# Orders of loop and prologue changed in a decoder trunk kernel, and prologue weights moved in pairs of chunks

### What does this kernel compute?

```python
h = rmsnorm(x, norm1_g)
proj = h @ w_in                                  # 1024 x (512 a, 512 q, 512 k, 512 v, 256 p)
y_a = chunked_sgu(a_in, sgu_norm_g, sgu_w, sgu_b)    # gelu, per-head norm, causal 128-chunks
y_b = stick_breaking_attention(q, k, v)              # 8 heads x 64
y_c = causal_pool_mixer(p_in, pool_w, pool_scale)    # trailing windows 2/4/8/16 minus the token
x = x + rmsnorm_per_head(concat(y_a, y_b, y_c)) @ w_o
h = rmsnorm(x, norm2_g)
x = x + conv_gated_ffn(h, w_up, conv_w, conv_b, w_down)
return rmsnorm(x, final_g)

# stick breaking, for keys s < t:
log_a = log_sigmoid(z) + (reverse exclusive cumsum of log_sigmoid(-z))
out = exp(log_a) @ v
```

### What does the change do?

The diff does five things. The weights lie in memory in pairs of chunks, and one DMA moves a pair (512 KB) into two neighbouring places of the ring, so the ring has three places of a pair. In the prologue, the two sums of squares on TensorE (`sum_x`) and the transposition behind the first stand later among the projections, and the calls of the other engines are reordered to match. In the loop, ScalarE calls `high_v` ahead of the gates, and VectorE calls `scale_k` and `low_v` ahead of the addition and the scan of the step. GpSimd's seven window additions are spread over steps 0, 1 and 2 where they all stood in step 0, and `subtract_token` stands in step 3 where it stood in step 1. The order of SyncE's last prologue loads changes too.

```diff
--- before.py
+++ after.py
@@ -375,7 +375,7 @@
         wide_bc = [y_acc] + proj
 
 
-        g_loaded, gains_loaded, at_loaded, w_loaded = sem("g_loaded"), sem("gains_loaded"), sem("at_loaded"), sems("w_loaded", WRING)
+        g_loaded, gains_loaded, at_loaded, w_loaded = sem("g_loaded"), sem("gains_loaded"), sem("at_loaded"), sems("w_loaded", WRING // 2)
         xr_loaded = sems("xr_loaded", 2)
 
         table_ready, const_zero, const_ready, comb_ready, carry_ready, index_ready = (
@@ -591,9 +591,12 @@
                 sp.dma_start(m["x_tok"][:], io["x_tokens"][X, b]).then_inc(tok_loaded, 16)
 
             def load_w(w):
+                pair, slot = w // 2, w % WRING
+                if w % 2:
+                    return
                 if w >= WRING:
-                    sp.wait_ge(w_split, w - WRING + 1)
-                sp.dma_start(m["w_raw"][:, w % WRING], io["w_first"][w]).then_inc(w_loaded[w % WRING], 16)
+                    sp.wait_ge(w_split, w - WRING + 2)
+                sp.dma_start(m["w_raw"][:, slot:slot + 2].rearrange("p a n -> p (a n)"), io["w_first"][pair]).then_inc(w_loaded[pair % (WRING // 2)], 16)
 
             def move_k(J):
 
@@ -640,12 +643,12 @@
                 load_w(W_V + 2 * half + 1)
             load_w(W_V + 4)
             load_w(W_V + 5)
+            load_x(NT - 2, 0)
+            load_x(NT - 2, 1)
             move_k(0)
             load_w(W_V + 6)
+            move_k(1)
             load_w(W_V + 7)
-            load_x(NT - 2, 0)
-            load_x(NT - 2, 1)
-            move_k(1)
             load_x(NT - 2, 2)
             load_x(NT - 2, 3)
             load_tokens(NT - 2, 0)
@@ -832,14 +835,15 @@
                 (two(window[hi, 1]), own_cols(sum8[hi], 0), own_cols(sum8[hi], 8)),
             ]
 
-            def add_windows():
-                for n, (out, a, b) in enumerate(window_steps):
+            def add_windows(steps):
+                for n in steps:
+                    out, a, b = window_steps[n]
                     if n:
                         pool.wait_ge(window_step, n)
                     else:
                         pool.wait_ge(taken, 2)
                     pool.tensor_tensor(out, a, b, ALU.add).then_inc(window_step, 1)
-                pool.wait_ge(window_step, len(window_steps))
+                pool.wait_ge(window_step, steps.stop)
 
             def subtract_token():
 
@@ -871,17 +875,17 @@
             for q in range(XQ):
                 low_x(NT - 1, q)
             inverse_rms(NT - 1)
-            low_x(X_PREV, 0)
-            low_x(X_PREV, 1)
+            for q in range(XQ):
+                low_x(X_PREV, q)
             low_k(0)
-            low_x(X_PREV, 2)
-            low_x(X_PREV, 3)
+            low_k(1)
             inverse_rms(X_PREV)
-            low_k(1)
-            for q in range(XQ):
-                low_x(NT - 2, q)
+            low_x(NT - 2, 0)
+            low_x(NT - 2, 1)
             bring_carry(0)
             bring_carry(1)
+            low_x(NT - 2, 2)
+            low_x(NT - 2, 3)
 
             for n in range(NU + AV_LAG):
                 J = job_before(n)
@@ -898,10 +902,14 @@
                     inverse_rms(X)
                 if n == 0:
                     inverse_rms(NT - 2)
-                    add_windows()
-                if n == 1:
+                    add_windows(range(0, 3))
+                if n == 2:
+                    pool.wait_ge(pow_done, place_of(NT - 3) + 1)
+                    add_windows(range(5, 7))
+                if n == 3:
                     subtract_token()
                 if n == 1:
+                    add_windows(range(3, 5))
                     pool.wait_ge(v_mean, 1)
                     pool.tensor_tensor(m["v_stat"][:, 2], m["v_stat"][:, 1], m["minus_half"][:, 0:16], ALU.pow).then_inc(v_pow, 1)
                 if n == FIRST[1] + 3:
@@ -957,7 +965,7 @@
         def _(act):
             def high_w(w):
 
-                act.wait_ge(w_loaded[w % WRING], 16 * (w // WRING + 1))
+                act.wait_ge(w_loaded[w // 2 % (WRING // 2)], 16 * (w // WRING + 1))
                 if w == W_CTX:
                     act.wait_ge(q_done, 1)
                 if w == W_K:
@@ -1089,18 +1097,23 @@
             high_q(1)
             for w in range(W_K, W_K + 4):
                 high_w(w)
-            keep_rms(NT - 1)
             for w in range(W_K + 4, W_V):
                 high_w(w)
             for q in range(XQ):
                 high_x(X_PREV, q)
                 square_x(X_PREV, q)
+            high_w(W_V)
+            high_w(W_V + 1)
+            keep_rms(NT - 1)
+            high_w(W_V + 2)
             high_k(0)
-            for w in range(W_V, W_END):
+            high_w(W_V + 3)
+            high_w(W_V + 4)
+            high_k(1)
+            for w in range(W_V + 5, W_END):
                 high_w(w)
             high_x(NT - 2, 0)
             high_x(NT - 2, 1)
-            high_k(1)
             high_x(NT - 2, 2)
             high_x(NT - 2, 3)
             high_v(2)
@@ -1142,17 +1155,16 @@
                 act.activation(m["y_hi"][:, c], m["y_t"][:, c], ACT.Copy, scale=m["g_mix"][:, c:c + 1]).then_inc(y_high, 1)
 
             for n in range(NU + AV_LAG):
+                J = job_before(n)
+                if J is not None and v_job(J):
+                    high_v(J)
                 if n < NU:
                     gates(n)
                 X, s = x_step(n)
                 if n == 2:
                     keep_rms(NT - 2)
-                J = job_before(n)
-                if J is not None:
-                    if k_job(J):
-                        high_k(J)
-                    else:
-                        high_v(J)
+                if J is not None and k_job(J):
+                    high_k(J)
                 step = last_step(n)
                 if step in (9, 10):
                     copy_b(step - 9)
@@ -1454,17 +1466,17 @@
             low_w(W_CTX + 3)
             low_q(0)
             low_q(1)
+            take("u", 1)
+            for w in range(W_K, W_K + 4):
+                low_w(w)
             fold_squares(NT - 1)
-            take("u", 1)
-            low_w(W_K)
-            low_w(W_K + 1)
+            take("v", 0)
+            low_w(W_K + 4)
+            low_w(W_K + 5)
             mean_rms(NT - 1)
-            low_w(W_K + 2)
+            low_w(W_K + 6)
             spread_rms(NT - 1)
-            low_w(W_K + 3)
-            take("v", 0)
-            for w in range(W_K + 4, W_V):
-                low_w(w)
+            low_w(W_K + 7)
             dve.wait_ge(const_ready, 5)
             dve.wait_ge(const_zero, 3)
             for half in range(2):
@@ -1480,16 +1492,16 @@
                 src = m["q_t"][:, :, a].rearrange("p h (b t) -> p h b t", b=NBLK)[:, :, :, 0:HALO]
                 dve.tensor_copy(dst, src.bitcast(F32)).then_inc(q_halo_ready, 1)
             mark_queries(NT - 1)
+            low_w(W_V)
             scale_k(0)
+            low_w(W_V + 1)
+            scale_k(1)
+            low_w(W_V + 2)
+            low_w(W_V + 3)
             fold_squares(X_PREV)
-            for w in range(W_V, W_V + 4):
+            for w in range(W_V + 4, W_END):
                 low_w(w)
             mean_rms(X_PREV)
-            low_w(W_V + 4)
-            low_w(W_V + 5)
-            scale_k(1)
-            low_w(W_V + 6)
-            low_w(W_V + 7)
             take("v", 1)
             low_v(2)
 
@@ -1563,6 +1575,12 @@
                 if n == 1:
                     spread_rms(NT - 2)
                 sums = sums_of(n - AV_LAG) if n >= AV_LAG else []
+                J = job_before(n)
+                if J is not None:
+                    if k_job(J):
+                        scale_k(J)
+                    else:
+                        low_v(J)
                 if sums:
                     add_y(sums[0])
                 if n < NU:
@@ -1571,12 +1589,6 @@
                         weigh(n)
                     if n == LAST[T] and T:
                         mark_queries(T - 1)
-                J = job_before(n)
-                if J is not None:
-                    if k_job(J):
-                        scale_k(J)
-                    else:
-                        low_v(J)
                 if TURN_LAG <= n < NU + TURN_LAG:
                     low_att(n - TURN_LAG)
                 if len(sums) > 1:
@@ -1907,8 +1919,6 @@
                     pe.wait_ge(w_split, W_CTX + k // 2 + 1)
                     if j:
                         pe.wait_ge(xlo_done, 2 * XQ + k // KQ + 1)
-                    elif k == 5:
-                        sum_x(NT - 1)
                     for b in range(2):
                         mm = split_products(pe, out[:, b * 256:(b + 1) * 256], [(*v_tokens(2 * j + b, k), m["wc_hi"][:, k], m["wc_lo"][:, k])],
                                             first=k == b == 0, last=k == KD - 1 and b == 1)
@@ -1931,14 +1941,15 @@
                         if k == KD - 1 and j % 2:
                             mm.then_inc(job_done, 1)
 
```

(12 more changed lines are left out.)

### Where does the old version spend its time?

The page is one execution under the profiler, slowest core; times in us unless marked ns, Lnnn a source line. Parts: engine busy times, 40 slices in busy tenths (PEclk is TensorE's granted clock), DMA queues, the critical chain, the costliest instruction groups (busy, mean ns, idle before and its releaser), DMA issues.

```text
span 633.4 us, 11203 instructions; the slowest of 8 cores (619.1 to 633.4 us)
## 1 busy us (share of the span) xinstructions
PE 572.6 (90%) x4164; PEld 540.9 (85%) x4164; DVE 394.0 (62%) x676; ACT 315.8 (50%) x594; POOL 298.0 (47%) x319
## 2 busy tenths in 40 slices
PE   6888488869798998989999899998999999999995
PEld 5888477759697987979989787898899999999995
DVE  3685815565657466885666688676666776664442
ACT  5572437234334353555534565364766667534440
POOL 5431434833214142664735456565598889800000
PEclk9897799969799998999999999699999999999998
DMA  6756554332515134141302232375377676316501
GB/s 172 211 179 198 165 138 130 91 99 64 137 51 118 65 80 121 53 116 51 84 35 50 51 135 68 100 257 169 124 258 227 187 228 184 142 36 200 186 38 67
DMA packets 37190, 80.21 MB, mean 127 GB/s; under 512 B 6800, under 2 KB 15376, under 8 KB 37008
## 3 DMA queue, kind: packets, MB, share of 16 engines
q1 hardware_dynamic: 37136, 79.49, 42.4%
HBM read 68.45 MB, written 1.05 MB: 110 GB/s over the span
## 4 chain that ended last, share of the span: by engine, by line
PE 40%; issue 19%; POOL 17%; DVE 8%; DMA 7%; ACT 6%; SPq 1%; POOLq 0%; DVEq 0%; ACTq 0%
POOL gate L814 6%; PE turned L212 5%; PE turned L213 5%; PE turned L214 5%; PE proj L212 4%; PE proj L213 4%; PE proj L214 4%; POOL x_lo L764 3%; PE z L212 3%; DMA w_raw<-in_w_first 3%; PE z L213 2%; PE z L214 2%; PE z L1830 2%; POOL k_tmp L790 1%; DMA k_t<-k_tmp 1%
## 5 line engine op out<-in xcount | busy, mean ns | idle before, releaser
L936 POOL TENSOR_TENSOR up_lo<-up_raw,up_hi 128x1024 fp32r<-128x1024 f32 x28 | 68.2, 2446 | 20.6 <-ACT up_hi L1204 20.3
L212 PE MATMUL proj<-x_hi,wk_hi 128*128 128x256 f32 x256 | 75.2, 294 | 2.8 <-DVE v_t L1335 2.4
L213 PE MATMUL proj<-x_lo,wk_hi 128*128 128x256 f32 x256 | 73.2, 286 | 0.0
L214 PE MATMUL proj<-x_hi,wk_lo 128*128 128x256 f32 x256 | 73.1, 286 | 0.0
L808 POOL COPY carry<-keep 128x2 f32<-128x2 f32 (+1 forms) x56 | 12.7, 228 | 113.1 <-DVE keep L1366 63.3
L764 POOL TENSOR_TENSOR x_lo<-x_raw,x_hi 128x512 fp32r<-128x512 f32 x36 | 47.8, 1333 | 28.6 <-ACT x_hi L985 28.5
L212 PE MATMUL proj<-wv_hi,x_hi 128*128 128x512 f32 x128 | 53.0, 414 | 0.0
L212 PEld LDWEIGHTS proj<-x_hi,wk_hi 128*128 128x128 f32 x256 | 49.9, 195 | 3.5 <-DVE v_t L1335 2.6
L213 PE MATMUL proj<-wv_lo,x_hi 128*128 128x512 f32 x128 | 50.6, 395 | 0.0
L214 PE MATMUL proj<-wv_hi,x_lo 128*128 128x512 f32 x128 | 50.5, 395 | 0.0
L213 PEld LDWEIGHTS proj<-x_lo,wk_hi 128*128 128x128 f32 x256 | 49.9, 195 | 0.0
(11 more groups left out here) (307 smaller groups left out, 1980.2 us busy)
## 6 DMA issues: line engine op xcount, KB each, us to landing
up_raw<-in_w_up SPq DMA_DIRECT2D x30, 512.0 KB, 4.7
wd_raw<-in_w_down SPq DMA_DIRECT2D x16, 704.0 KB, 5.9
w_raw<-in_w_first SPq DMA_DIRECT2D x36, 256.0 KB, 5.6
x_raw<-in_x_tiles SPq DMA_DIRECT2D x32, 256.0 KB, 3.2
k_t<-k_tmp SPq DMA_DIRECT2D x64, 128.0 KB, 2.4
x_tok<-in_x_tokens SPq DMA_DIRECT2D x14, 512.0 KB, 3.5
up_raw_more<-in_w_up SPq DMA_DIRECT2D x14, 512.0 KB, 4.8
wo_raw<-in_w_o SPq DMA_DIRECT2D x8, 512.0 KB, 3.7
```

The source lines that it names most:

```text
L212: pe.matmul(out, sh, mh, start=first and i == 0, stop=False)
L213: pe.matmul(out, sh, ml, start=False, stop=False)
L214: mm = pe.matmul(out, sl, mh, start=False, stop=last and i == n - 1)
L936: pool.tensor_tensor(m["up_lo"][:, i % 4], up_raw(i).rearrange("p (k f) -> p k f", k=KD), m["up_hi"][:, i % 4].bitcast(F32), ALU.subtract) ...
```

### What were the times without the change?

| what | value |
| --- | --- |
| median of 3 runs | 632.0 us (631.93 to 639.59) |
| profiled execution: time, span of its slowest core | 635.15 us, 633.4 us |
| spans of the 8 cores | 619.1 to 633.4 us |
| TensorE matmul busy | 572.6 us, 90% |
| VectorE, ScalarE, GpSimd busy | 394.0, 315.8, 298.0 us |
| 0 to 150 us: TensorE busy | 116.8 us |
| 150 to 450 us: TensorE busy | 281.3 us |

### What did the forecast say?

With TensorE busy 90% and the loop near solid, the prediction sought gains in TensorE's idle first 132 us: 2.8 + 4 + 4 + 1 = 11.8 us, of which it kept about 9 to 10, giving 622.5 us, 80% range 615 to 630.

### Faster or slower?

New time over old: 0.969, so faster.

| | before | after |
| --- | --- | --- |
| median | 632.0 us | 610.8 us (610.1 to 611.8, 4 runs) |
| ratio, 95% interval | | 0.969 (0.964 to 0.974) |
| profiled execution, span of its slowest core | 635.15 us, 633.4 us | 610.55 us, 608.8 us |
| TensorE busy | 572.6 us | 561.0 us |
| granted clock, mean, by core | 0.948 to 0.967 | 0.969 to 0.976 |

The account below looks back on a forecast made before the run.

Parts of the forecast that it names:

- the loop near solid: Loop and feed-forward stage: TensorE near solid there, so what can be won lies in the first 132 us.
- the longest wait, 7.4 at the second tile: Second tile's moved keys: TensorE waits 7.4 us, of which 4 us was counted as gained.
- VectorE scaling the keys ahead of its scan: Second tile's keys: said to help the second key block alike, within the 4 us counted of the 7.4.
- some 2 us of its sum: Whole kernel: lower granted clock after denser work and scalar and GpSimd chains leave about 9 to 10 of 11.8 us.
- taking the subtraction and two window steps from ahead of the key split: GpSimd before the second tile's keys: brings the key split and all after it some 3 to 4 us forward.
- moving the two square sums: Prologue on TensorE: sums put behind ready work; the 2.8 us wait goes, 4 us gained of the 8.2.
- a new wait of 3 to 5 us for the value weights: First value projection: TensorE meets a new wait of 3 to 5 us, as value weights are split later.
- The paired moves: Prologue weight loads: same bytes, half the issues; 0 back of the 6.6 us wait, give or take 2.
- its way to a slower kernel: First value projection: three-place ring and later value split hold it over 8.2 us, ending at 637 us; slower 0.04.

### Why was the prediction wrong?

The forecast was 622.5 us, with a range of 615 to 630; the kernel took 610.8 instead of 632.0. The direction was right, and the forecast gain of 9.5 us was less than half of the measured 21.1.

**The main cause: VectorE scales the keys ahead of the scan in every step of the loop.** With that one call moved in the kernel before, and nothing else, the time fell by 15.4 us to 616.8; with that one call put back in the changed kernel, it rose by 15.6 us to 626.4. It is some three quarters of the 21.1 us.

The prediction looked for the gain in the first 132 us only and called the loop near solid (TensorE is busy 281.3 us of the 300 from 150 to 450 us, 94%). That is the step that failed. Of 21.5 us that TensorE waited for moved keys before, it counted the longest wait, 7.4 at the second tile, and left out six more, 14.1 us in total, one at each later boundary. It even named the mechanism, VectorE scaling the keys ahead of its scan, but only for the second tile. A busy share of 94% over 300 us hides a gap of 1.7 to 3.4 us that comes back with every tile. The chain behind such a gap, on core 5 before, in front of the boundary at 204.6 us:

```profile
193.91 0.64 PE L1824 MATMUL z<-k_t,q_t 128*128 128x256 f32 x4
...
195.22 1.40 DVE L1366 TENSOR_TENSOR_SCAN keep<-keep,here 128x256 f32<-128x256 f32 x2
196.65 0.69 DVE L1377 TENSOR_TENSOR gate<-z,keep 128x512 f32<-128x512 f32 x1
197.36 0.69 DVE L1329 TENSOR_TENSOR k_tmp<-proj,rstd_bc 128x512 f32<-128x512 f32 x1
...
198.80 1.30 POOL L790 TENSOR_TENSOR k_tmp<-k_tmp 128x512 fp32r<-128x512 f32 x1 [3.66 <-ACT k_tmp L1013]
200.12 2.51 SPq L611 DMA_DIRECT2D k_t<-k_tmp  x4
204.61 1.78 PE L1830 MATMUL z<-k_t,q_halo 128*32 128x256 f32 x9 [2.68 <-DMA k_t<-k_tmp]
```

The scaling stands behind a scan that waits for the step's own scores, and from the scaling to the landed keys there are 7.2 us. After:

```profile
178.34 0.64 PE L1836 MATMUL z<-k_t,q_t 128*128 128x256 f32 x4
...
179.53 0.69 DVE L1341 TENSOR_TENSOR k_tmp<-proj,rstd_bc 128x512 f32<-128x512 f32 x1 [3.00 <-DMA k_t<-k_tmp]
180.26 0.64 ACT L1021 ACTIVATE k_tmp<-k_tmp 128x512 fp32r<-128x512 f32 x1 [0.16 <-DVE k_tmp L1341]
180.47 2.39 DVE L1378 TENSOR_TENSOR_SCAN keep<-keep,here 128x256 f32<-128x256 f32 x2
180.97 1.34 POOL L793 TENSOR_TENSOR k_tmp<-k_tmp 128x512 fp32r<-128x512 f32 x1 [3.66 <-ACT k_tmp L1021]
182.34 2.51 SPq L614 DMA_DIRECT2D k_t<-k_tmp  x4
```

The scaling starts 1.2 us behind the step's first scores instead of 3.5, now held only by the shared key buffer, which the first block's move has to leave. The scan pays 0.8 us for it: it starts 2.1 us behind the scores where it started 1.3 behind. TensorE does not notice: its waits for the scan's result in the loop were 0.4 us before and are 0.2 after.

**The clock gave on top, where the prediction took off.** It kept some 2 us of its sum back, for a lower granted clock behind denser work and for the other engines' chains. The reason misread the rows of the kernel before, where the low clock stands in and behind idleness:

```profile
124.00:132.00 8.00, 0.60 (x3) 0.17 (x1) 6.34 (x9) 3.84 (x9) 4.73 (x8) 0.66 0.56 113
132.00:145.00 13.00, 12.98 (x70) 11.33 (x71) 6.29 (x13) 4.84 (x11) 1.21 (x3) 0.82 0.34 116
175.00:200.00 25.00, 25.00 (x177) 23.33 (x177) 13.81 (x24) 11.31 (x25) 6.29 (x9) 1.00 0.25 64
```

The columns are stretch, us, busy us of the engines (TensorE first), granted clock, DMA share, GB/s. TensorE worked 0.60 of the first 8 us, at 0.66; the clock was still 0.82 in the 13 us behind; and over 25 us of work without a pause it was 1.00. So with fewer gaps the clock rose. Stretches of core 5 before: the gap at the boundary, then the time behind it:

```profile
165.00:168.40 3.40, 0.01 (x1) 0.01 (x1) 3.37 (x6) 0.09 (x1) 1.52 (x3) 0.87 0.95 213
168.40:175.00 6.60, 6.60 (x29) 5.74 (x30) 2.40 (x5) 1.24 (x3) 0.30 (x2) 0.55 0.32 117
```

and after:

```profile
154.50:155.50 1.00, 0.05 (x1) 0.00 (x0) 1.00 (x2) 0.69 (x1) 1.00 (x2) 1.00 0.82 237
155.50:162.00 6.50, 6.49 (x41) 5.73 (x42) 3.32 (x7) 1.08 (x4) 0.60 (x3) 1.00 0.33 122
```

Behind the gap of 3.4 us the clock was near its lower level of 1.2 GHz for most of the next 6.6 us (0.55 in the mean), and 29 matmuls were done; behind the gap of 1.0 us it stayed at 2.4 GHz and 41 were done. One whole tile, before and after:

```profile
168.40:204.60 36.20, 33.53 (x212) 30.32 (x212) 20.78 (x34) 14.49 (x32) 9.67 (x17) 0.92 0.32 84
```

```profile
155.50:186.70 31.20, 30.85 (x212) 28.17 (x212) 19.71 (x36) 14.34 (x32) 9.30 (x18) 1.00 0.36 95
```

The same 212 matmuls; 2.3 us less idle and 2.7 us less busy. From the start of the second tile (tile 6) to the output projection core 5 was idle 17.0 us before and 4.5 after, and busy 250.6 and 242.7: of 20.4 us on this core 12.5 are waits, and 7.9 are the same work done faster, most of it in the tiles where the mean clock rose from between 0.92 and 0.96 to 1.00. The Trainium skill, "TensorE: Matmul & The Clock Gate", section "What's actually happening", says that the array's default state is the throttled one and that activity releases it; by that rule a gap can cost more than its length. This trace agrees for the longer gaps (0.55 behind 3.4 us of idleness); behind the shortest three of the six, 1.7 to 1.8 us, the clock stayed at 1.00.

**GpSimd's windows: the mechanism was right, the size a little low.** The prediction gave 4 us to taking the subtraction and two window steps from ahead of the key split. With the seven additions and the subtraction put back in their old steps the changed kernel took 615.9 us, 5.0 more, and the longest wait for keys was 10.9 us instead of 6.7.

**The prologue: one wait was forecast well, the worth was not.** The prediction gave nearly 7 us to moving the two square sums, net of a new wait of 3 to 5 us for the value weights. The waits of 8.2 and 2.8 us are gone, and the new one is there, 5.1 us. Not in its sum were longer waits for the split key weights (0.4 us before, 4.2 after, in the mean of the cores) and for the norms that VectorE spreads over a tile (0.7 and 3.3, in the first 100 us). TensorE's first attention scores came some 4 us earlier: at 84.6 us in the median of the cores, where three kernels with the old prologue read 90.6, 88.3 and 88.3. With the old orders of the prologue and single chunks put back, and all else as changed, the second tile (tile 6) was reached 1.8 us later, and the time was 613.2 to 621.6 us in four runs (ratio 0.972 to 0.987, against 0.964 to 0.974). The lower runs and the stages put the prologue's share at 0 to 3 us. Why not more is left is only argued: up to the second tile's keys TensorE depends on VectorE, ScalarE, GpSimd and the moves, and where it came earlier it waited longer.

**The paired moves: right in the time, not in what they do.** With single chunks put back the changed kernel took 611.3 us against 610.8; the prediction gave the pairs 0, give or take 2. But its way to a slower kernel had the ring of three pairs hold up the first value projection, and the pairs did the reverse: TensorE's wait for the split value weights was 10.1 us in the mean of the cores with single chunks and 6.0 with pairs, and the first scores came 3.5 us earlier with pairs. Without the pairs the reordered prologue had its first scores at 88.1 us, the old one at 88.3: there the waits that the reordering removed came back in front of the value weights.

The terms as measured: 15.5 for the keys scaled first, 5.0 for the windows, 0 to 3 for the prologue with its pairs, of which the pairs 0.5. They add to the 21.1 us of the whole within their scatter. Handling the values ahead, on ScalarE before the sigmoids and on VectorE before the scan, was not tried alone; without it the stretch from tile 6 to the output projection was 248.2 us, with it 247.5.

### What carries over to other kernels?

Before a stage is called solid, list its waits with their number of times: six waits of 1.7 to 3.4 us at the loop's boundaries were worth 15.5 us, nearly twice the longest single wait of the prologue (8.2). Price such a gap with the time that the clock stays low behind it, from the busy time of equal work before and behind. An operation that starts a long chain across engines, here scaling, rounding, splitting and moving the keys, goes ahead of work on its engine that waits for something else, even if that work is on TensorE's own path and, as here, starts 0.8 us later for it. And a wait that is removed ahead of another one is worth only what the next wait leaves of it: put the change back alone and compare the stages.

### What did the runs show of the hardware?

The price of a gap on TensorE had not been expected: behind 3.4 us of waiting the granted clock was 0.55 for 6.6 us, behind 2.7 us it was 0.73 for 6.4 us, and behind 1.8 and 1.0 us it stayed at 1.00. The rows of the second and of the third case, core 5 before:

```profile
204.60:211.00 6.40, 6.39 (x33) 5.50 (x34) 3.03 (x7) 1.24 (x3) 0.32 (x3) 0.73 0.40 143
278.30:280.10 1.80, 0.06 (x2) 0.05 (x2) 1.55 (x4) 1.41 (x4) 0.53 (x3) 1.00 0.95 182
280.10:286.00 5.90, 5.90 (x40) 5.27 (x41) 4.29 (x7) 2.38 (x6) 2.36 (x6) 1.00 0.29 82
```

With the same orders, the prologue's weights came in 36 chunks of 256 KB with a median of 4.6 to 5.8 us from issue to landing (by core), and in 18 pairs of 512 KB with 5.1 to 6.4 us; the kernel's time differed by 0.5 us.
